# Attention scores of three heads by split one-pass products in place of f32 products

**Trace summary.** The page is one execution under the profiler, slowest core; times in us unless marked ns, Lnnn a source line. Parts: engine busy times, 40 slices in busy tenths (PEclk is TensorE's granted clock), DMA queues, the critical chain, the costliest instruction groups (busy, mean ns, idle before and its releaser), DMA issues.

```text
span 505.9 us, 9282 instructions; the slowest of 8 cores (502.3 to 505.9 us)
## 1 busy us (share of the span) xinstructions
PE 494.3 (98%) x4092; PEld 483.1 (96%) x4092; DVE 161.2 (32%) x408; ACT 105.3 (21%) x211; POOL 74.9 (15%) x70
## 2 busy tenths in 40 slices
PE   7999999999999999999999999999999999999994
PEld 6989999999999998989999989999999999999994
DVE  1497546406370220202302073463321111110154
ACT  1244421212222420303020133320101111000032
POOL 3043331103230243444200000000000000000000
PEclk9899999999999999999999999999999999999999
DMA  8997525703526043231404088556888888888841
GB/s 262 319 327 234 198 94 198 250 2 119 164 87 123 1 154 119 80 128 30 158 1 168 1 245 282 202 188 224 285 282 295 297 290 296 292 306 284 275 124 42
DMA packets 16684, 93.91 MB, mean 186 GB/s; under 512 B 3076, under 2 KB 3716, under 8 KB 6660
## 3 DMA queue, kind: packets, MB, share of 16 engines
q1 hardware_dynamic: 14788, 87.81, 52.3%
q0 software_dynamic: 1280, 4.20, 2.7%
q10 hardware_dynamic: 576, 1.31, 1.0%
HBM read 91.72 MB, written 1.60 MB: 184 GB/s over the span
## 4 chain that ended last, share of the span: by engine, by line
PE 47%; issue 46%; DVE 2%; DMA 2%; ACT 1%; POOL 0%; DVEq 0%; POOLq 0%; SPq 0%; ACTq 0%
PE pre L502 20%; PE acc L526 16%; PE pre L485 8%; DMA h_sb<-x_own 2%; PE pre L638 1%; DVE w_lo_sb L1060 1%; POOL w_lo_sb L395 0%; DVE place_g_sb L1038 0%; PE m L533 0%; ACT w_hi_sb L845 0%; PE m L576 0%; DVE sq_sum_pre_sb L1017 0%; DVEq L1246 0%; DVE later_sb L1247 0%; DVE place_n_sb L1461 0%
## 5 line engine op out<-in xcount | busy, mean ns | idle before, releaser
L526 PE MATMUL acc<-place_n_sb,w_sb 128*128 128x129 f32 (+1 forms) x992 | 117.5, 278 | 2.6 <-DVE place_n_sb L1023 2.6
L526 PEld LDWEIGHTS acc<-place_n_sb,w_sb 128*128 128x128 f32 x992 | 114.8, 194 | 3.8 <-issue 3.6
L502 PE MATMUL pre<-w_hi_sb,x_hi_sb 128*128 128x256 f32 (+1 forms) x336 | 95.9, 285 | 0.0
L502 PE MATMUL pre<-w_lo_sb,x_hi_sb 128*128 128x256 f32 (+1 forms) x336 | 94.7, 282 | 0.0
L502 PE MATMUL pre<-w_hi_sb,x_lo_sb 128*128 128x256 f32 (+1 forms) x336 | 94.7, 282 | 0.0
L502 PEld LDWEIGHTS pre<-w_hi_sb,x_lo_sb 128*128 128x128 f32 x336 | 63.6, 189 | 0.0
L502 PEld LDWEIGHTS pre<-w_hi_sb,x_hi_sb 128*128 128x128 f32 x336 | 63.4, 189 | 0.0
L502 PEld LDWEIGHTS pre<-w_lo_sb,x_hi_sb 128*128 128x128 f32 x336 | 63.3, 188 | 0.0
L526 PE MATMUL acc<-place_a_sb,w_sb 128*128 128x129 f32 x352 | 40.1, 274 | 0.0
L526 PEld LDWEIGHTS acc<-place_a_sb,w_sb 128*128 128x128 f32 x352 | 39.7, 191 | 0.0
L450 POOL TENSOR_TENSOR place_s_sb<-h_sb 128x129 f32<-128x129 f32 x1 | 0.4, 402 | 231.4 <-DVE h_sb L1448 231.4
(11 more groups left out here) (287 smaller groups left out, 556.6 us busy)
## 6 DMA issues: line engine op xcount, KB each, us to landing
w_sb<-w_pieces SPq DMA_DIRECT2D x51, 1024.0 KB, 6.4
w_wide_sb<-w_pieces SPq DMA_DIRECT2D x25, 1024.0 KB, 6.4
place_g_sb<-x_pre SPq DMA_DIRECT2D x5, 512.0 KB, 14.7
place_v_sb<-w_pieces SPq DMA_DIRECT2D x2, 1024.0 KB, 18.5
w_sb<-w_pieces ACTq DMA_DIRECT2D x2, 512.0 KB, 8.3
place_k_sb<-x_pre SPq DMA_DIRECT2D x2, 512.0 KB, 16.0
h_sb<-x_own SPq DMA_DIRECT2D x1, 524.0 KB, 9.3
k_own<-own_sk_sb SPq DMA_DIRECT2D x1, 258.0 KB
```

What stands on the lines that cost most here:

```text
L502: mm = nc.tensor.matmul(pre[:, n % 2, 0:2 * c].rearrange("p (b c) -> p b c", b=2), xp[:, j, k, :], wp[:, k:k + KD + 1:KD, 0:c], start=(k = ...
L526: mm = nc.tensor.matmul(acc[:, g % ACC, b * n:(b + 1) * n], weights(p)[:, tile, :], x, start=(starts and t == 0), stop=(ends and t == len( ...
```

**Timings so far.**

| what | value |
|---|---|
| time, median of 3 runs | 508.69 us (507.9 to 508.95) |
| time of the profiled execution | 507.6 us |
| span of its slowest core (core 6) | 505.9 us |
| spans of all cores | 502.3 to 505.9 us |
| PE busy in that span | 494.3 us (98%) |
| DVE, ACT, POOL busy | 161.2, 105.3, 74.9 us |
| granted TensorE clock, mean over cores | 0.995 to 0.999 |
| attention section | about 291 to 343 us of the span |

**Task.**

```python
def stick_breaking(q, k, v, bias, q_pos, k_pos):
    z = (jnp.einsum('bqhd,bkhd->bhqk', q, k).astype(jnp.float32) * (SB_HEAD_DIM ** -0.5)
         + bias.astype(jnp.float32)[None, :, None, None])
    mask = k_pos[None, :] < q_pos[:, None]
    log_keep = jnp.where(mask, jax.nn.log_sigmoid(-z), 0.0)
    later = lax.cumsum(log_keep, axis=3, reverse=True) - log_keep
    a = jnp.where(mask, jnp.exp(jax.nn.log_sigmoid(z) + later), 0.0)
    return jnp.einsum('bhqk,bkhd->bqhd', a.astype(v.dtype), v)
```

**Patch.** For heads 1 to 3 the scores are computed from split operands: `query_hi`/`query_lo` (all four heads at once, 4 x 128 columns) and `key_hi`/`key_lo` (1024 columns, one buffer of each, refilled head by head). PE issues, for each half of the keys, three float32r products instead of one f32 product. Head 0 stays as it was. ACT rounds (`query_hi` once, `key_hi` per head), DVE subtracts (`query_lo` once, `key_lo` per head). The new semaphores are `query_rounded`, `key_rounded` and `key_split`; `round_key(n)` waits until `scores(n - 1)` is done, since the buffers are reused.

```diff
--- before.py
+++ after.py
@@ -272,6 +272,8 @@
                 nc.sbuf_tensor("w_hi_sb", [P, TILES, P + H], F32R) as w_hi, nc.sbuf_tensor("w_lo_sb", [P, TILES, P + H], F32R) as w_lo:
             pass
         keep, prob = (sb(n, [P, T])[:, :] for n in ("keep", "prob"))
+        key_hi, key_lo = (sb(n, [P, T], F32R) for n in ("key_hi", "key_lo"))
+        query_hi, query_lo = (sb(n, [P, H, P], F32R) for n in ("query_hi", "query_lo"))
         left = sb("left", [P, T + 1])[:, :]
         prob_T = sb("prob_T", [P, KD, P])
         u = sb("u", [P, KF, NT])
@@ -702,8 +704,15 @@
                         pe.wait_ge(pre_read, WINDOW["sv", 1] + NPRE)
                         pe.wait_ge(acc_read, GROUP["sk", 1] + 1)
                         pe.wait_ge(sem("mask_ready"), 1)
+                    if n:
+                        pe.wait_ge(sem("key_split"), n)
                     for half in range(2):
-                        nc.tensor.matmul(pre[:, half, :], own["sq"][:, n, 0:P], kT[:, n, half * 512:(half + 1) * 512], start=True, stop=half == 0)
+                        keys = slice(half * 512, (half + 1) * 512)
+                        if n == 0:
+                            nc.tensor.matmul(pre[:, half, :], own["sq"][:, n, 0:P], kT[:, n, keys], start=True, stop=half == 0)
+                            continue
+                        for part, (query, key) in enumerate(((query_lo, key_hi), (query_hi, key_hi), (query_hi, key_lo))):
+                            nc.tensor.matmul(pre[:, half, :], query[:, n, :], key[:, keys], start=part == 0, stop=part == 2 and half == 0)
                     nc.tensor.matmul(pre[:, 1, 512 - P:512], ident_short[:, :], hidden_short[:, :], start=False, stop=True).then_inc(sem("z_ready"), 1)
 
                 def turn(n):
@@ -952,7 +961,14 @@
                     nc.scalar.activation(prob_T[:, 0:H, :], by_head(m0), ACT.Copy)
                     nc.scalar.activation(prob_T[:, H:2 * H, :], by_head(m1), ACT.Copy).then_inc(sem("prob_turned"), 1)
 
+                def round_key(n):
+
+                    sc.wait_ge(sem("z_ready"), n)
+                    nc.scalar.activation(key_hi[:, :], kT[:, n, :], ACT.Copy).then_inc(sem("key_rounded"), 1)
+
                 sigmoids(0)
+                nc.scalar.activation(query_hi[:, :, :], own["sq"][:, :, 0:P], ACT.Copy).then_inc(sem("query_rounded"), 1)
+                round_key(1)
                 open_gates(7)
                 for n in range(H):
                     for kind, i in AMONG_HEADS[2 * n:2 * n + 1]:
@@ -961,6 +977,8 @@
                     copy_turned(n)
                     if n + 1 < H:
                         sigmoids(n + 1)
+                    if n + 2 < H:
+                        round_key(n + 2)
                     for kind, i in AMONG_HEADS[2 * n + 1:2 * n + 2]:
                         if kind == "g":
                             open_gates(i)
@@ -1383,7 +1401,16 @@
                     else:
                         take_branch(i // 2, i % 2)
 
+                def split_key(n):
+
+                    if n == 1:
+                        dve.wait_ge(sem("query_rounded"), 1)
+                        nc.vector.tensor_tensor(query_lo[:, :, :], own["sq"][:, :, 0:P], query_hi[:, :, :].bitcast(F32), ALU.subtract)
+                    dve.wait_ge(sem("key_rounded"), n)
+                    nc.vector.tensor_tensor(key_lo[:, :], kT[:, n, :], key_hi[:, :].bitcast(F32), ALU.subtract).then_inc(sem("key_split"), 1)
+
                 attend(0)
+                split_key(1)
                 take_gates(7)
                 dve.wait_ge(sem("sv_turned"), 1)
                 nc.vector.tensor_copy(v_tok[:, NPRE, :], m0[:, :]).then_inc(sem("v_tok_ready"), 1)
@@ -1391,6 +1418,8 @@
                     take_among(*AMONG_HEADS[2 * n])
                     if n + 1 < H:
                         attend(n + 1)
+                        if n + 2 < H:
+                            split_key(n + 2)
                     else:
                         dve.wait_ge(sem("ys_dec_summed"), 1)
                         nc.vector.tensor_reduce(branch[:, 2, :, DEC], by_head(m2), AX.X, ALU.add).then_inc(sem("ys_dec_ready"), 1)
```

**Forecast.** PE was taken to bound the kernel, without slack in the attention section. A stall of +1.74 us less a gain of 0.98 us gave +0.77 us, 509.5 us from a median of 508.69; range 508.0 to 511.1.

**After the run.** Change in run time: +0.19%.

| | before | after |
|---|---|---|
| median of the runs made together | 508.40 us | 509.56 us |
| ratio of after to before, 95% interval | | 1.0019 (1.0010 to 1.0028) |
| span of the profiled execution's slowest core | 505.9 us | 508.5 us |
| PE busy in it | 494.3 us | 494.1 us |

The ratio is 0.97 us of 508.4, with 0.5 to 1.4 us as its interval: a little slower, at the edge of what counted as no change. The medians hold all runs, also three of the changed kernel's 14 that were disturbed and took 527 to 534 us; the ratio leaves those out.

A forecast was written before the change was run, and what follows sets the result against it.

The forecast's parts named there:

- What bounds: Attention section and the stretch behind it: PE has no slack, so a microsecond there moves the end by a microsecond.
- The wait of 0.24 us ahead of `turn(0)`: Ahead of the first `turn`: PE already waits 0.24 us for DVE's copy to `v_tok`, with nothing to spare.
- The stall: Ahead of `turn(0)`: two subtractions queued before the `v_tok` copy lengthen PE's wait by 1.74 us, from 0.24 to 1.98.
- The gain of the products: Scores of heads 1 to 3: six float32r products for two f32, 0.33 us a head, 0.98 us; lower bound 0.74.
- the 1.39: Scores of heads 1 to 3: the six float32r products take 1.39 us up to the mask product.
- The sum, +0.77: Whole kernel: +1.74 of stall minus 0.98 of gain makes +0.77 us, bounds +0.6 and +1.2.
- ACT's roundings, the later `key_lo` and the waits at `key_split`: Attention heads: hidden in idle time or done before PE needs them, so they cost nothing.
- Rival B: Ahead of the first `turn`: PE stalls no more, the 0.98 us gain stands alone, time 507.7 us; chance 0.09.
- E: Scores of heads 1 to 3: three products together no quicker than the f32 product, +1.74, 510.4 us; chance 0.03.
- D: DVE: a subtraction takes 3.33 us instead of 1.23, adding 2.1 us, 511.6 us; chance 0.03.
- Rival C: Behind PE's gap at the first `turn`: TensorE's clock falls, 1.6 us lost, 511.1 us; chance 0.07.
- products that start more than 0.24 us apart: Float32r products of the scores: starts further apart than 0.24 us would show the prediction wrong.

The follow-up runs named there:

- early split: Changed kernel with queries and head 1's keys rounded and subtracted ahead of the last window of `sv`; ratio 0.9983 to the kernel before, section -0.92 us.
- splits alone: Changed kernel with plain f32 products back for heads 1 to 3, roundings, subtractions and waits kept; ratio 1.0034 to the kernel before, section +1.74 us.
- query split alone: Changed kernel with only the queries rounded and subtracted ahead of the last window of `sv`; ratio 1.0002 to the kernel before, section +0.22 us.
- run with POOL: Changed kernel with `query_lo` and head 1's `key_lo` subtracted by POOL instead of DVE; ratio 1.0073 to the kernel before, 3.7 us.

**Why the prediction held, point by point.**

- What bounds: PE without slack in the section, so that a microsecond there is one at the end. The section moved by +0.79 and the ratio of the runs by 0.97 us (0.5 to 1.4); for the early split -0.92 and -0.9.
- The wait of 0.24 us ahead of `turn(0)` and its cause: confirmed by taking the copy out of its way. Its size was not 0.24 but about 0.16 to 0.18 us, since the prediction counted it between weight loads. The error hurt nothing, as only the growth of the wait enters the sum.
- The stall, predicted to grow by 1.74 us: 1.74 in the section with the splits alone, 1.73 between `prob` and the copy in the trace. Each instruction counts with its distance of starts (0.60 and 1.14), not its duration: the query split alone was worth 0.57.
- The gain of the products, predicted 0.98 us: 0.94 against the splits alone, 0.92 with the head split early. The term was a little too large: 0.31 us a head, not 0.33. The six products take 307.46 - 305.97 = 1.49 us up to the mask product, not the 1.39 that the prediction named as a sign of being right: the first starts 0.32 us ahead of the second, as in the earlier trace rows. But it also starts earlier behind the first transpose, by 305.97 - 305.15 = 0.82 us against 301.77 - 300.87 = 0.90, which gives 0.08 of that tenth back. The lower bound, 0.74 us, charged 0.08 a head for it, and that was too much. Rule and row of the Trainium skill's back-to-back gap ("TensorE: Matmul & The Clock Gate") part here too: the starts are 0.23 us apart, not 0.216, and by 0.216 the gain would have been 1.28.
- The sum, +0.77: +0.79 in the section. The two terms add up: +1.74 (splits alone) and -0.92 (head split early) make +0.82. The time, 509.5 from a median of 508.69: 509.56. But the median before was 508.40 among these runs, and without the disturbed ones the changed kernel's is 509.42; by the ratio the change cost 0.97 us, not 0.77. That the time agrees to 0.1 us is luck.
- ACT's roundings, the later `key_lo` and the waits at `key_split` at no cost: no wait is found at any of them in the changed kernel.
- Rival B (no stall) and E (no gain) are out by the trace and the splits alone; D didn't occur. A subtraction of 3.33 us does occur where POOL works beside DVE, as the run with POOL shows, and in the changed kernel POOL doesn't work there.
- Rival C did not occur: the clock stayed at its upper level behind the gap, 1.90 us by the trace's own count. Whether it turns "a little beyond my 2 us", as I wrote, is open. In this section 2.91 us made it fall on three cores of eight and 4.17 us on all eight, and no run has a gap between 1.90 and 2.91 us there; the 2.60 us with a fall stand at the program's start.
- Said under "what would show it wrong": products that start more than 0.24 us apart. The first two of each run do, by 0.32, and yet the step was right; the test should have left out the first.

**What to carry to other kernels.**

Before adding work to an engine that is idle on average, find the release in its list that the bound engine already waits for (here one of 0.2 us, named "issue") and keep new instructions behind it or far ahead of it; the distance of starts of each instruction in between is paid almost in full (0.57 us of 0.60, 1.73 of 1.74, 2.27 of 2.28). Moving them behind it helps only as far as their own consumer is not just as near. If buffers overlap those of an earlier stage, the memory decides how early the work can be done, so look for places that are dead by then.

**What the runs showed of the hardware.**

DVE and POOL operations that both read two operands from SBUF did not run side by side: at each of the three meetings on core 5 and at the one at 26.8 us, the one that came second began its work only about when the first ended. It ended 2.14, 2.14, 1.08 and 1.08 us behind the first, a little less than the 2.29, 2.4, 1.23 and 1.23 us that it takes alone. So POOL, idle as it was, cost 2.75 us on DVE. The Trainium skill ("SBUF — State Buffer", SBUF: two separate sides) describes an exclusive lock on a shared pair of ports, held for the whole instruction; the trace agrees, with 3.15, 4.33 and 3.12 us for operations of 2.29, about 2.4 and 1.23.

The granted clock fell to 1.2 GHz at gaps of PE (idle time of the weight loads) of 4.17 us on all eight cores and of 2.91 us on three of eight, for a price of 1.3 to 2.7 us each. At 1.90 us it fell on none of the eight, neither in the changed kernel nor with the splits alone. With equal gaps in one execution some cores fell and others did not, and at the program's start 2.60 us were followed by a fall and 2.96 us were not the earlier trace rows. So in this range the length of the gap alone doesn't settle it; what else does is not shown. With eight cores the slowest decides.
